# Low parts of the first two output weights on GpSimd instead of VectorE in a stick-breaking encoder layer

## The diff under test

VectorE no longer makes the low parts of the output weights `j` = 0 and `j` = 1; GpSimd makes them, in the place of its empty last `step`, with the same operands and as soon as ScalarE has counted each high part. VectorE's first own low part (`j` = 2) gets a wait for both GpSimd increments of `w_ready`, which keeps the counter in order.

```diff
@@ gpsimd
                 for u in range(2):
                     step(2 * i + 1 + u, (1 + u) % 2)
-            step(PAIRS - 1, 1, proj=False)
+            for j in range(2):
+                n = WO_UNIT + j
+                pool.wait_ge(w_hi_ready, n + 1)
+                nc.gpsimd.tensor_tensor(hnT_lo[:, j, :], raw[:, n % 2, :], hnT_hi[:, j, :].bitcast(F32),
+                                        ALU.subtract).then_inc(w_ready, 1)
             pool.wait_ge(w_ready, UNITS1)
@@ vector
                 n = WO_UNIT + j
+                if j == 2:
+                    dve.wait_ge(w_ready, n)
                 dve.wait_ge(w_hi_ready, n + 1)
...
                         o_add(p, 1)
-                        split_wo_lo(0)
                         continue
                     if tail and s == 0:
                         o_lo_sub(0)
-                        split_wo_lo(1)
                         o_lo_sub(1)
```

## The computation

```python
hn = rmsnorm(x, ln_mix_pre)
q, k, v = split(hn @ w_qkv, 3)                     # 16 heads of 64
z = (q @ k.T) * scale                              # per head
log_stay = where(before, log_sigmoid(-z), 0)
log_pass = cumsum(log_stay, reverse) - log_stay
a = where(before, exp(log_sigmoid(z) + log_pass), 0)
o = (a @ v) @ w_o
x = x + rmsnorm(o, ln_mix_post)
hn = rmsnorm(x, ln_ffn_pre)
x = x + rmsnorm((silu(hn @ w_g) * (hn @ w_u)) @ w_down, ln_ffn_post)
```

## Where the time went without the edit

| | us |
|---|---|
| median of 3 runs | 1277.12 (1275.8 to 1277.52) |
| the profiled execution, device time | 1279.53 |
| its span, first to last instruction | 1277.4 |
| TensorE busy | 1238.0 (97%) |
| VectorE busy | 955.7 (75%) |
| ScalarE busy | 648.6 (51%) |
| GpSimd busy | 509.3 (40%) |

### Profiler output for the unedited kernel

One profiled execution on the slowest core, in us unless ns is written; L12 is line 12 of the kernel. 1 busy time (PEld: TensorE's weight loads), 2 busy tenths in 40 slices (PEclk: granted clock), 3 DMA queues, 4 the chain that ended last, 5 costly groups with the idle time before them and its releaser, 6 DMA issues.

```text
span 1277.4 us, 17934 instructions
## 1 busy us (share of the span) xinstructions
PE 1238.0 (97%) x6288; PEld 1045.7 (82%) x6288; DVE 955.7 (75%) x1088; ACT 648.6 (51%) x1205; POOL 509.3 (40%) x394
## 2 busy tenths in 40 slices
PE   6999999999999997799989999999999999999997
PEld 6888888888888886687878888888888888888886
DVE  7699899898999899746768666667666677585557
ACT  5677777777767677434443223223223334554443
POOL 2110111101011000046447677666667666574443
PEclk9999999999999999899999999999999999999999
DMA  5110101000000000432414534534544438986643
GB/s 214 34 34 18 34 18 34 32 18 33 17 33 18 32 17 1 149 100 99 135 59 177 190 138 151 187 127 164 182 153 150 176 124 300 337 282 194 197 132 132
DMA packets 58748, 147.51 MB, mean 115 GB/s; under 512 B 5168, under 2 KB 5168, under 8 KB 58672
## 3 DMA queue, kind: packets, MB, share of 16 engines
q1 hardware_dynamic: 58096, 144.46, 32.8%
q10 hardware_dynamic: 576, 2.10, 0.5%
HBM read 106.43 MB, written 40.11 MB: 115 GB/s over the span
## 4 chain that ended last, share of the span: by engine, by line
PE 89%; DVE 5%; POOL 2%; ACT 1%; DMA 1%; issue 1%; SPq 0%; DVEq 0%; POOLq 0%; ACTq 0%
PE bank L1818 11%; PE bank L1820 11%; PE bank L1822 11%; PE bank L1637 7%; PE bank L1638 6%; PE bank L1639 6%; PE bank L1898 5%; PE bank L1900 5%; PE bank L1899 5%; PE bank L1737 4%; PE bank L1711 3%; PE bank L1713 3%; PE bank L1757 3%; PE bank L1756 2%; PE bank L1685 1%; PE bank L1686 1%
## 5 line engine op out<-in xcount | busy, mean ns | idle before, releaser
L1088 POOL TENSOR_TENSOR w_lo<-raw,w_hi 128x1024 fp32r<-128x1024 f32 x21 | 51.8, 2468 | 368.7 <-ACT w_hi L745 368.7
L1303 DVE TENSOR_TENSOR_SCAN stay<-stay,diag_one 128x256 f32<-128x256 f32 (+7 forms) x128 | 180.0, 1407 | 3.7 <-ACT stay L861 3.7
L1487 DVE TENSOR_TENSOR wl<-wraw,wh 128x512 fp32r<-128x512 f32 x77 | 107.1, 1418 | 70.6 <-ACT wh L1017 70.6
L753 ACT ACTIVATE AT_hi<-bank 128x512 fp32r<-128x512 f32 (+1 forms) x160 | 89.0, 557 | 135.9 <-PE bank L1737 135.2
L1128 POOL TENSOR_TENSOR wl<-tl,wh 128x512 fp32r<-128x512 f32 x63 | 93.9, 1491 | 123.8 <-DVE t2f L1416 94.0
L1182 POOL TENSOR_TENSOR hl<-raw,hh 128x512 fp32r<-128x512 f32 x77 | 111.1, 1458 | 79.0 <-ACT hh L1015 79.0
L1818 PE MATMUL bank<-S_hi,wh 128*128 128x512 f32 x348 | 135.7, 390 | 1.6 <-POOL wl L1128 1.6
L1822 PE MATMUL bank<-S_hi,wl 128*128 128x512 f32 x348 | 135.4, 389 | 0.0
L1820 PE MATMUL bank<-S_lo,wh 128*128 128x512 f32 x348 | 135.4, 389 | 0.0
L1637 PE MATMUL bank<-hnT_hi,w_hi 128*128 128x512 f32 x336 | 134.2, 399 | 0.0
L1638 PE MATMUL bank<-hnT_lo,w_hi 128*128 128x512 f32 x336 | 132.2, 393 | 0.0
(11 more groups left out here) (166 smaller groups left out, 3059.3 us busy)
## 6 DMA issues: line engine op xcount, KB each, us to landing
raw<-in_units SPq DMA_DIRECT2D x76, 512.0 KB, 4.0
raw<-hops SPq DMA_DIRECT2D x77, 256.0 KB, 3.5
wdr<-in_units SPq DMA_DIRECT2D x22, 512.0 KB, 6.2
wsums<-wdT SPq DMA_DIRECT2D x11, 1024.0 KB, 4.9
hops<-S SPq DMA_DIRECT2D x11, 1024.0 KB, 4.9
wraw<-wsums SPq DMA_DIRECT2D x44, 256.0 KB, 3.4
hops<-H SPq DMA_DIRECT2D x11, 768.0 KB, 3.3
wraw<-in_units SPq DMA_DIRECT2D x33, 256.0 KB, 3.9
```

What stands on the lines that cost most here:

```text
L1303: nc.vector.tensor_tensor_scan(st, st, diag_one[:, 0:w], 0.0, ALU.mult, ALU.add).then_inc(scan_done, 1)
```

## Forecast, written ahead of the run

TensorE bounded the span (busy 97%), but at the tail's start VectorE's end-to-end instructions set TensorE's restart. Shift 3.04 or 2.87 us less 0.64, taken as +2.3, on 1277.12 gave 1279.4 us; range 1277.8 to 1281.0.

## Timing with the edit

The edit hardly moved the run time (+0.14%).

The changed kernel takes 1278.47 us (median of 22 runs, 1277.1 to 1281.46) against 1276.97 us before (22 runs beside them, 1275.01 to 1279.86). The ratio is 1.0014, 95% interval 1.0008 to 1.0021: by the ratio 1.8 us slower, between 1.0 and 2.7 (the two medians in the table lie 1.5 us apart). The prediction was +2.3 us, 0.18%, and "within 0.2%" as the likeliest case. The direction, the place and the mechanism were right; the forecast size is inside the interval, at its upper side.

What follows compares the result with a forecast made beforehand.

Steps and rivals of the forecast that it cites:

- the likeliest case: Whole kernel: time within 0.2% of the kernel before, chance 0.60; the sum was 1279.4 us, 0.18% up.
- The saving: Before output tile 0's low part: without weight 0's subtraction VectorE starts it earlier, limited by ScalarE's high part, -0.64 us.
- The first stall: VectorE's product 128x384 at 508.51 waits for GpSimd's weight 0 subtraction, delaying everything behind it on VectorE by 1.39 us.
- The second stall: GpSimd's weight 1 subtraction stalls VectorE's scan 128x640; whole shift +3.04 us if a scan holds GpSimd up, otherwise +2.87.
- the price of GpSimd's wait: GpSimd's weight 1 subtraction, waiting for the scan 128x768, ends 2.27 us after it, as in the output product.
- The sum: Whole span: both stalls less the saving, +2.40 or +2.23 us, taken as +2.3, giving 1279.4 us.
- doesn't move: Before the second stall: ScalarE's high part of weight 1 keeps its time, so GpSimd is ready at 512.28.
- One stall only.: Rival: the scan 128x640 isn't stalled, +0.75 us, 1277.9 us; chance 0.13, shared with a partly absorbed shift.
- The clock: TensorE behind its restart: time at half clock could change cost by -0.4 to +1.3 us; 0 taken.
- the longer time at half that one rival wanted: Rival: both stalls, TensorE at half clock beyond 4.25 us, up to 6.82, after restart; 1279.7 to 1280.7 us, chance 0.35.
- the fall behind the restart at 641.13: TensorE's clock fell there after 2.28 us idle, for 3.41 us; used to bound the clock cost.
- The signs of being wrong: Product or scan keeps its length alone, restart before 520 us, or time behind it changes by over 1.3 us.

Runs made afterwards that it cites:

- weight 1 alone: Against the changed kernel, GpSimd subtracts weight 1 only and weight 0's low part is left out; scan 128x384 to TensorE's restart 11.84 us, repeat 11.83, ratio 0.9996.
- changed, again: Second profiled execution of the changed kernel, no further edit; from scan 128x384 to TensorE's restart 15.30 us.
- both left out: Against the changed kernel, GpSimd only counts with one-column memsets and nobody makes low parts 0 and 1; ratio to the kernel before 0.9990.
- weight 1 only, later: Against the changed kernel, weight 0's low part left out, three one-column memsets before GpSimd's weight 1 subtraction; scan 128x384 to TensorE's restart 12.23 us.
- changed: First profiled execution of the changed kernel; from scan 128x384 to TensorE's restart 14.73 us, ratio to the kernel before 1.0014.
- changed, third: Third profiled execution of the changed kernel, no further edit; from scan 128x384 to TensorE's restart 14.72 us.
- weight 0 only: Against the changed kernel, GpSimd subtracts weight 0 only and weight 1 goes back to VectorE; scan 128x384 to TensorE's restart 13.19 us.

## Looking back

### Why the prediction held, point by point

- **The saving, -0.64 us.** R is 11.83 and 11.84 us where GpSimd's work stalled nobody, 0.62 to 0.63 less than before. Right.
- **The first stall, +1.39 us.** The product was predicted at 1.9 us and took 1.89, 1.90 and 1.89; the instruction behind it started 1.34 us later against the ruler (509.13 - 504.81 = 4.32, before 508.98 - 506.00 = 2.98). Right, since the same pair of instructions had collided in the same way in the loop.
- **The second stall, the whole shift +3.04 or +2.87.** `o_add` moved by 2.90 us (11.54 behind the ruler's start, 8.64 before). The term is 0.14 us too high: 0.05 comes from the first stall, and 0.09 from the price of GpSimd's wait. GpSimd came 0.24 us before the end of the scan 128x768, took 2.42 us, and ended 2.18 us behind the scan, where the prediction took 2.27 from the earlier trace rows. Where GpSimd surely waited for a scan or a product alone it ended 2.14 to 2.22 us behind it, so 2.18 fits a wait; but without one it would have ended only 0.06 us earlier (2.36), and this instruction alone can't tell the two. The rule of the Trainium skill ("SBUF — State Buffer", "Who interferes with whom") is borne out elsewhere, by GpSimd's waits of 0.88 to 1.34 us for a scan. The prediction had no row of a scan with GpSimd behind it and so left 2.87 open; the trace of before has one, at 54.50 and 55.48, and it was overlooked.
- **The sum, +2.3 us.** R gives +2.27, +2.84 and +2.26. The middle one comes from a step that was wrong as it was put: that ScalarE's high part of weight 1 "doesn't move". It moved by 0.9 us in one execution of three, and GpSimd's second instruction then stalled the product 128x768 instead of the scan. That the sum came within 0.6 us of the measured shift even so is luck.
- **"One stall only."** The reason given against it was too strong. Whether the second stall comes depends on where GpSimd's instruction lands; with weight 1 alone it didn't come at all. In the changed kernel it came three times out of three, in two places. That it came at all wasn't secured by the prediction's rows: with the same two instructions a hand-over can also go the other way.
- **The clock.** Nothing shows the longer time at half that one rival wanted: 4.30, 4.64 and 4.36 us behind the restart in the changed kernel, 4.25 and 5.90 in the kernel before. Taking 0 was right. The idle time ahead of the restart didn't grow to 6.5 us either but to 5.75 and 5.72, and to 7.05 in the second execution. The other row that the prediction drew on, the fall behind the restart at 641.13, doesn't belong to that place as such: it came in seven executions with an idle of 2.28 or 2.29 us ahead, and not in the seven with 1.14 to 1.17. But there is a low stretch that the prediction missed, inside R. It began 2.7 to 2.9 us behind the ruler's start in three executions (changed, again; both left out; weight 1 only, later), and these are the three in which ScalarE's high part of weight 1 was late by 0.9 to 1.1 us. In three others (changed; changed, third; weight 0 only) it began at 4.9 to 5.4 us, too late for that, and the high part was on time. It isn't the stalls' doing alone, since two of the six had none; neither execution of before has it. Why it comes stays open.
- **The signs of being wrong.** Taken by the letter, all three that the prediction named appear: the restart of the changed kernel came at 519.54, before 520; the time behind it changed by 1.9 us (758.9 to 757.1), more than 1.3; and in the second execution the scan 128x640 kept its length. The first two were drawn too narrow. On the clock of the trace of before the restart would stand at 518.46 + 2.27 = 520.73; the start of the ruler alone scatters by 1.5 us, and the two executions of before differ by 1.7 us behind the restart. The third is a real miss of the place, not of the mechanism.
- **What was left open.** R says +2.3 to +2.8 us, +2.45 in the mean of the three, the timed runs 1.8 (1.0 to 2.7). The two agree within the interval. Whether the smaller middle has a cause, such as the collision at 637 us, which VectorE lost in both executions of before and in one of three of the changed kernel, five executions can't settle.

### What to carry to other kernels

An idle engine isn't free room: look at what the busy engine does in the window in which the new work will run, and whether the same pair has met elsewhere in the trace; a collision found there priced the first stall here to 0.05 us. It doesn't say which instruction the next one will hit: a shift of half a microsecond moved the second stall or did away with it. Before an instruction is moved off a critical engine, see what that engine waits for next; if it is another engine's result, a change of order can give most of the gain (0.57 of 0.63 us here). Where single spans scatter by more than the effect, measure from the last instruction that the change can't reach to the first one behind it.

### What the runs showed of the hardware

- A VectorE instruction with two inputs in SBUF (a product as well as a scan) and a GpSimd instruction that reads SBUF exclude one another for a whole instruction. The stalled VectorE instruction ends its own length less about 0.12 us after GpSimd's end (1.89, 3.02, 3.03, 1.72 us measured here). A GpSimd memset of 128x1024 (0.95 us) ran beside a scan with neither of them longer; a copy (1.04 us, one input) was held up by a scan and stalled the product behind it.
- The instruction that waits first doesn't always go first. GpSimd, waiting since 0.58 to 0.60 us into a scan of 1.47 us, was passed by VectorE's next product in two runs and had to wait for it too (3.94 us instead of 2.36); waiting since 0.14 us into the scan it went first, and the product waited 2.1 us. Waiting since 0.98 us into a scan of 2.29 us it went first in all fourteen profiled executions.
- Two such instructions that begin within 0.03 us of each other can go either way from one execution to the next (VectorE 0.69 or 1.83 us at 637 us, seven executions each).
